# Two-layer trunk with 32 experts on one core: the up matrices issued from ScalarE's hardware queue

## The edit

ScalarE issues the up matrix of expert e + 3 after it has copied the last result block of expert e. SyncE issues gate and down as before. The first three experts of a layer stay with SyncE as a whole. Places, sizes and semaphores of the transfers are the same.

```diff
+        def expert_weights(queue, l, e, p, which):
+            s = 3 * p + which
+            src = (w_gate, w_up, w_down)[which][bass.ds(l, 1), bass.ds(e, 1)]
+            if (p, which) == (2, 1):
+                ...
+                queue.dma_start(up3[0]..., src[:, 0:4, :]).then_inc(w_arr[s], 16)
+                queue.dma_start(up3[1]..., src[:, 4:8, :]).then_inc(up3_arr, 16)
+                return
+            ...
+            queue.dma_start(dst, src).then_inc(w_arr[s], 16)
...
 def follow(done, e, p):                      # SyncE
     n = sp.value_load(nblk[0:1, done], min_val=1, max_val=NB_MAX)
     sp.reg_add(cnt, cnt, n)
     c = sp.snap(cnt)
     sp.wait_ge(u_full, c + 1)
-    expert_weights(l, e, p, 0)
-    expert_weights(l, e, p, 1)
+    expert_weights(sp, l, e, p, 0)
     sp.wait_ge(y_full, c + 1)
-    expert_weights(l, e, p, 2)
+    expert_weights(sp, l, e, p, 2)
...
-def expert(done, p):                         # ScalarE
+def expert(done, p, behind=None):
     nb = ac.value_load(nblk[0:1, done], min_val=1, max_val=NB_MAX)
     with ac.Fori(0, nb):
         ...
         ac.activation(yrow[p], bank[4][:, 0:256], ACT.Copy).then_inc(y_done, 1)
         ac.reg_add(cnt, cnt, 1)
         ac.reg_add(written[p], written[p], 1)
+    if behind is not None:
+        expert_weights(ac, l, behind, p, 1)

-with ac.Fori(0, ROUNDS) as i:
+with ac.Fori(0, ROUNDS - 1) as i:
     for p in range(SETS):
-        expert(bass.ds(i * SETS + p, 1), p)
-for e in range(ROUNDS * SETS, NE):
+        expert(bass.ds(i * SETS + p, 1), p, i * SETS + (p + SETS))
+for e in range((ROUNDS - 1) * SETS, NE - SETS):
+    expert(slice(e, e + 1), e % SETS, e + SETS)
+for e in range(NE - SETS, NE):
     expert(slice(e, e + 1), e % SETS)
```

More of the change, by code:

```diff
@@ L464, in program @@
         block = ctx.enter_context(nc.Block())
+        def expert_weights(queue, l, e, p, which):
+            s = 3 * p + which
+            src = (w_gate, w_up, w_down)[which][bass.ds(l, 1), bass.ds(e, 1)]
+            if (p, which) == (2, 1):
+                src = src.rearrange("a b (q k) n -> q (a b k) n", q=P)
+                queue.dma_start(up3[0].rearrange("p (k n) -> p k n", n=F), src[:, 0:4, :]).then_inc(w_arr[s], 16)
+                queue.dma_start(up3[1].rearrange("p (k n) -> p k n", n=F), src[:, 4:8, :]).then_inc(up3_arr, 16)
+                return
+            if (p, which) == (2, 0):
+                dst, src = gate3, src.rearrange("a b (q k) n -> q (a b k n)", q=P)
+            elif which == 2:
+                dst, src = slot4[(2, 5, 6)[p]], src.rearrange("a b (k q) n -> q (a b k) n", q=P)
+            else:
+                dst, src = slots[s], src.rearrange("a b (q k) n -> q (a b k n)", q=P)
+            queue.dma_start(dst, src).then_inc(w_arr[s], 16)
         @block.sync
@@ L475, in _ @@
             dram = {"in": w_in, "bra": w_branch_a, "brb": w_branch_b, "out": w_out}
[L477 to L492, removed]
             for l in range(DEPTH):
@@ L539, in _ @@
                         sp.sem_inc(passed_sp, 1)
-                    expert_weights(l, e, e, w)
+                    expert_weights(sp, l, e, e, w)
                 sp.wait_ge(hn_done, (l + 1) * 2 * NT)
                 sp.sem_inc(passed_sp, 1)
-                expert_weights(l, 2, 2, 1)
+                expert_weights(sp, l, 2, 2, 1)
                 sp.wait_ge(rt_full, l * 3 + 1)
                 sp.sem_inc(passed_sp, 1)
-                expert_weights(l, 2, 2, 0)
+                expert_weights(sp, l, 2, 2, 0)
                 sp.wait_ge(routed, l + 1)
```

## What the kernel has to compute

```python
def hier_moe(x, norm_g, w_rg, w_re, w_gate, w_up, w_down):
    h = rms_norm(x, norm_g).reshape(t, d)
    ...                       # router: group, top 2 experts of it, weights
    def expert_block(args):
        xblk, e = args
        return (jax.nn.silu(xblk @ w_gate[e]) * (xblk @ w_up[e])) @ w_down[e]
    yb = lax.map(expert_block, (xb, block_e)).reshape(buf, d)
    y = jax.ops.segment_sum(yb.astype(jnp.float32) * buf_w[:, None], buf_tok, num_segments=t)
    return x + y.reshape(bsz, s, d).astype(x.dtype)
```

## Baseline

| | |
|---|---|
| profiled execution | 2230.33 us |
| its span | 2228.7 us |
| PE busy | 1953.3 us (88%) |
| ACT busy | 651.0 us (29%) |
| SyncE's hardware queue | 497.06 MB, 55.6% of 16 engines' span |
| GpSimd's queue | 41.77 MB, 5.5% |
| issue to landing, mix<-in_w_gate, x22 | 27.1 us, median |
| issue to landing, mix<-in_w_up, x22 | 31.1 us, median |
| issue to landing, mix<-in_w_down, x22 | 33.2 us, median |
| mean granted TensorE clock | 0.944 of full speed |

### Profiler output for the unedited kernel

The page is one execution under the profiler, slowest core; times in us unless marked ns, Lnnn a source line. Parts: engine busy times, 40 slices in busy tenths (PEclk is TensorE's granted clock), DMA queues, the critical chain, the costliest instruction groups (busy, mean ns, idle before and its releaser), DMA issues. The chain is left out here.

```text
span 2228.7 us, 47727 instructions
## 1 busy us (share of the span) xinstructions
PE 1953.3 (88%) x18402; PEld 1360.5 (61%) x18403; DVE 887.6 (40%) x2055; ACT 651.0 (29%) x1249; POOL 233.8 (10%) x445
## 2 busy tenths in 40 slices
PE   6999999999897987887489999999997998967873
PEld 4777677788754544554267776777886555534441
DVE  4685565435521211121448755844454221211112
ACT  3346654233211111110234475432322111111110
POOL 2000000000011211221300000000000222211122
PEclk9999999999998998998789999999998999988996
DMA  9522122224699999999822221121355999999994
GB/s 278 200 81 76 38 76 76 76 76 159 275 389 424 420 425 421 421 425 422 289 66 76 76 76 61 69 98 54 136 219 209 391 422 424 421 421 424 422 422 157
DMA packets 129832, 540.12 MB, mean 242 GB/s; under 512 B 20608, under 2 KB 22848, under 8 KB 110640
## 3 DMA queue, kind: packets, MB, share of 16 engines
q1 hardware_dynamic: 110048, 497.06, 55.6%
q0 software_dynamic: 19456, 41.77, 5.5%
q10 hardware_dynamic: 240, 0.09, 0.0%
HBM read 512.92 MB, written 28.05 MB: 243 GB/s over the span
## 5 line engine op out<-in xcount | busy, mean ns | idle before, releaser
L851 PE MATMUL bank<-hT_r,ring_r 128*128 128x512 f32 x1632 | 535.6, 402 | 13.1 <-DVE ring_r L1260 7.5
L851 PEld LDWEIGHTS bank<-hT_r,ring_r 128*128 128x128 f32 x1632 | 310.7, 190 | 95.5 <-issue 29.7
L851 PE MATMUL bank<-X_r,ring_r 128*128 128x512 f32 x816 | 321.3, 394 | 0.0
L632 POOL DMA_DIRECT2D results_by_slot<-work x384 | 190.9, 497 | 896.3 <-ACT work L1158 842.1
L1494 DVE TENSOR_TENSOR PT<-PT,bank 128x128 f32<-128x128 f32 x96 | 27.6, 287 | 603.0 <-ACT PT L1154 603.0
L1260 DVE TENSOR_TENSOR ring_r<-ring,ring_r 128x1024 fp32r<-128x1024 f32 x166 | 201.6, 1222 | 135.0 <-ACT ring_r L1010 131.5
L896 PE MATMUL bank<-hn,PT 128*32 128x256 f32 x3136 | 192.1, 384 | 3.5 <-DVE PT L1458 3.5
L1010 ACT ACTIVATE ring_r<-ring 128x1024 fp32r<-128x1024 f32 x166 | 172.8, 1052 | 57.5 <-PE bank L851 35.4
L931 PE MATMUL bank<-mix,S 128*32 128x256 f32 x2176 | 144.2, 424 | 42.2 <-DMA mix<-in_w_up 42.2
L851 PEld LDWEIGHTS bank<-X_r,ring_r 128*128 128x128 f32 x816 | 155.5, 191 | 34.3 <-issue 3.9
L931 PE MATMUL bank<-ring,S 128*32 128x256 f32 x1984 | 127.6, 414 | 44.7 <-DMA ring<-in_w_up 40.1
(11 more groups left out here) (196 smaller groups left out, 2496.5 us busy)
## 6 DMA issues: line engine op xcount, KB each, us to landing
ring<-in_w_in SPq DMA_DIRECT2D x28, 2048.0 KB, 8.1
mix<-in_w_up SPq DMA_DIRECT2D x22, 2048.0 KB, 31.1
mix<-in_w_gate SPq DMA_DIRECT2D x22, 2048.0 KB, 27.1
ring<-in_w_up SPq DMA_DIRECT2D x22, 2048.0 KB, 29.5
ring<-in_w_gate SPq DMA_DIRECT2D x22, 2048.0 KB, 26.4
ring<-in_w_down SPq DMA_DIRECT2D x22, 2048.0 KB, 31.6
mix<-in_w_down SPq DMA_DIRECT2D x22, 2048.0 KB, 33.2
down<-in_w_down SPq DMA_DIRECT2D x20, 2048.0 KB, 31.9
```

Source lines behind the costliest of these rows:

```text
L632: pl.dma_start(ybuf[bass.ds(g * BLK, BLK), 256 * h:256 * (h + 1)], yrow[p][BLK * h:BLK * (h + 1), :]).then_inc(y_out[p], 16)
L851: ins = pe.matmul(ps[:, :], stationary, moving, start=first and j == 0, stop=last and j == 2)
```

## Expected

Transfers at about 422 GB/s were taken to set the pace. The body changes nothing and the tails lose 0 to 6 us, say 2, giving 2232 us, range 2223 to 2243; a 1% higher rate would give 2221.

## On the chip

New time over old: 1.002, so close to no change.

With the change the kernel takes 2236.18 us, the median of 14 runs (2231.43 to 2238.65), against 2231.89 us for the kernel before on the same chips (14 runs, 2229.02 to 2234.63). The ratio is 1.002, with a 95% interval of 1.0013 to 1.0027: slower by 4.3 us, small but clear of noise. It lies inside the range given, and on the edge between "within 0.2%" and "slower".

A forecast was written before the change was run, and what follows sets the result against it.

The forecast's parts named there:

- within 0.2%: Whole kernel: the case that the time stays within 0.2% of the kernel before, chance 0.53.
- slower: Whole kernel: the case slower by over 0.2%, from a longer tail or later result writes, chance 0.34.
- The body of the stage gains nothing: Expert stages: transfers already fill the DMA engines (share 1.02), so a second queue gains and loses nothing there.
- The tail loses: End of a stage: up runs ahead, gate lands last, PE reaches expert 31 some 3 us late.
- Even sharing: DMA engines in the tail: if two queues share them evenly, gate 29 lands near 28 us before the last byte.
- The size of the tail, about 3 us in layer 2: Layer 2's end: PE needs 26.0 us for experts 29 and 30, reaching expert 31 2 us before the last byte.
- What follows the start of expert 31: End of layer 2: the 17.9 us after expert 31 starts were to stay unchanged.
- This leaves no gap: Expert stages: up is issued 5.5 us later, but two further experts in flight keep the transfers without a gap.
- Two layers, twice the loss: Both layers' tails: if PE has as little slack in the first layer, the loss doubles, 0 to 6 us in sum.
- The estimate of 2 us: Both tails together: the loss taken from the span of 0 to 6 us, say 2.

## Looking back

### Why the prediction was right in its mechanism, and where it was off

**The body of the stage gains nothing: right.** It was said that the transfers already fill the DMA engines in the expert stages, so that a second queue has nothing to fill. The saturated stretches have 422 GB/s and a share of 1.01 to 1.02 after the change, as before it. The Trainium skill, "DMA: Bandwidth & Descriptors", section "Issuing engines are not separate DMA queues", states that transfers started by different engines run on the same 16 DMA engines and interleave; by the unchanged rate, this case agrees.

**The tail loses: right, and it is the main cause of the outcome.** It was said that up runs ahead, that gate of the last experts becomes the last to land, and that PE reaches the last expert late. The kernel became 4.3 us slower (ratio 1.002, 1.0013 to 1.0027), because the last up matrices, on a queue of their own, overtake the matrices that expert 29 needs. PE finishes expert 29 later against the last byte and still has expert 30 to do, so that it starts expert 31 after the last byte and no longer ahead of it. In layer 2 it started 1.5 us behind that byte, where it had been 3.7 us ahead.

Four runs bear on this. With only the up matrices of experts 30 and 31 on ScalarE's queue the ratio was 1.0027 (1.0017 to 1.0038). There up 29 is the matrix that is overtaken: expert 29 starts 24.2 us before the last byte instead of 34.6, needs 26.1 us for itself and expert 30, and expert 31 starts 2.0 us behind the byte. With only the up matrices of experts 27 to 31 there the ratio was 1.0021. With these five back on SyncE's queue and the others on ScalarE's it fell to 1.0006 (0.9997 to 1.0015), and expert 31 starts 3.4 us ahead of the byte. With all up matrices on ScalarE's queue, but in pieces of 4 KB, it started 2.9 us ahead, although the kernel as a whole became slower by a lower rate. The bytes are the same in all of these, and the rate in all but the last.

**Even sharing: this step failed.** The prediction let the two queues share the engines evenly. The trace shows turns by packet, with nearly equal counts (96 and 93 in 4 us) and unequal bytes (1.34 MB and 0.38 MB), since the pieces of up are 16 KB and those of down 4 KB. Up gets about as much as gate (0.90 MB and 0.80 MB in 4 us), but 3.5 times the rate of down. With up in pieces of 4 KB the shares turned as this says: near 1 to 1 against down, 1 to 4 against gate. The Trainium skill, "DMA: Bandwidth & Descriptors", section "Queues, rings and completion order", states that each DMA engine takes turns between queues packet by packet; the trace agrees in the equal counts.

**The size of the tail, about 3 us in layer 2: mis-sized.** The estimate put gate 29 at 28 us before the last byte and let PE work 26.0 us from there, so that it would reach expert 31 at 2 us before that byte. It came 1.5 us behind it, 3.5 us later than thought. Gate 29 came even earlier than thought, at 2151.53, some 31 us before the last byte, but PE needed 32.9 us from there to expert 31. Down 29 landed at 2164.12, 18.8 us before the byte, and held PE for 4.38 us in the middle of the expert's first block. Behind this wait the granted clock was 0.50, the lower of its two levels (1.2 and 2.4 GHz), where it had been 1.00 just before: the down matmuls took 3.64 us instead of 1.93 and the next block's first ones 4.37 instead of 3.64. The term left out is the wait for down with the slower matmuls behind it, which the uneven sharing makes. What follows the start of expert 31 was said to stay; from there to the start of the last block it is 8.0 us after and 9.7 before (2192.43 - 2184.44 and 2184.48 - 2174.80), because without a wait the granted clock had not fallen. This gives 1.7 us back.

**"This leaves no gap": not quite.** It was said that up, issued some 5.5 us later, leaves no gap in the transfers. The head of each stage, where only gate is queued until the y copy is done, moved 377 GB/s instead of 391 in its first 34 us in layer 2, and 379 instead of 394 in layer 1, about 1.1 us less work done per layer. Of this 0.6 us are seen at the end of layer 2, where the last byte came 451.0 us after the first gate instead of 450.4. With up issued late on the one old queue the ratio was 1.0008 (0.9999 to 1.0017). The runs allow for this term, but do not prove its size.

**Two layers, twice the loss: too simple.** In layer 1 the time from the first block to the start of the last grew by 3.6 us, near the 4.1 us of layer 2, but part of it came back: its last result went out only 2.9 us later where the last block had started 4.7 us later, because before the change its copy had waited 4.30 us for an earlier write.

**The estimate of 2 us** for the sum of 0 to 6 was below the 4.3 us measured; the term to blame is the wait for down. What stays open: with the up matrices of 30 and 31 alone taken back the ratio is 1.0013 (1.0004 to 1.0023), although expert 31 starts 3.0 us ahead of the last byte again. The intervals are too wide to divide the remaining 1 to 3 us between the head's gap, the lower clock behind longer waits and the result writes, which land in 6.6 us instead of 5.0.

### What to carry to other kernels

When the DMA engines are full, a second queue adds no rate; it only changes the order of arrival, and that is worth or costs what the last wait of the stage makes of it. So ask which matrix must land last and what work still follows it. Keep the transfers of the tail on one queue, in the order of use. Before two queues are mixed, compare the sizes of their contiguous pieces: here the queue with larger pieces took the larger share, 3.5 times as much with 16 KB against 4 KB.

### What was not expected of the hardware

- Two queues that both have work took turns by packet, with large packets against small ones: 96 packets with 1.34 MB against 93 packets with 0.38 MB in 4 us.
- Four transfers of 512 KB in pieces of 4 KB, instead of one of 2 MB in pieces of 16 KB (8 KB in one set of three), for a third of the bytes, lowered the saturated rate from 422 to 417 and 418 GB/s, with the share at 1.02 in both. In a stage that transfers fill for 450 us, this is 5 us.
- Four transfers out of 58, moved to another queue, made the kernel 1.0027 times as long (1.0017 to 1.0038), no less than the full change.
